# Row blocks transposed by DMA instead of TensorE, and the norm weight folded into W_in

**Trace summary.** The page is one execution under the profiler, slowest core; times in us unless marked ns, Lnnn a source line. Parts: engine busy times, 40 slices in busy tenths (PEclk is TensorE's granted clock), DMA queues, the critical chain, the costliest instruction groups (busy, mean ns, idle before and its releaser), DMA issues.

```text
span 528.9 us, 8320 instructions; the slowest of 8 cores (519.6 to 528.9 us)
## 1 busy us (share of the span) xinstructions
PE 424.4 (80%) x2312; PEld 197.8 (37%) x2312; DVE 396.7 (75%) x501; ACT 304.0 (57%) x440; POOL 257.0 (49%) x313
## 2 busy tenths in 40 slices
PE   1243677799887986979779889979979999999990
PEld 1111332334333432434334436434434446444440
DVE  1612599999999999989997766786775676687665
ACT  4002998998888998768775513335652543443322
POOL 4001478887867777766665722233330631233131
PEclk9995988889999999979989989999989999999996
DMA  8999723996965331233332340650133322322175
GB/s 220 168 150 208 207 88 99 194 181 130 197 178 193 119 100 64 91 108 120 119 116 90 130 168 19 193 172 34 76 120 120 102 81 81 101 80 81 40 251 213
DMA packets 28788, 68.72 MB, mean 130 GB/s; under 512 B 2403, under 2 KB 13667, under 8 KB 28726
## 3 DMA queue, kind: packets, MB, share of 16 engines
q1 hardware_dynamic: 17270, 55.07, 30.8%
q0 software_dynamic: 11472, 13.11, 17.2%
HBM read 63.64 MB, written 18.36 MB: 155 GB/s over the span
## 4 chain that ended last, share of the span: by engine, by line
PE 41%; DVE 23%; issue 13%; DMA 11%; ACT 5%; POOL 5%; DVEq 1%; POOLq 0%; ACTq 0%; SPq 0%
PE PG L294 13%; PE PO L461 9%; PE PA L294 9%; DVE WK L719 7%; DMA W_in<-a_w_in 5%; DMA XN<-x_p 3%; PE PR L319 3%; DVE WK L745 3%; DVE ST L752 2%; PE PO L272 2%; DVE WK L709 2%; DMA XR<-x_p 2%; DVE WK L783 2%; POOL HG L1063 2%; ACT L544 2%
## 5 line engine op out<-in xcount | busy, mean ns | idle before, releaser
L294 PE MATMUL PG<-UT,W_in 128*128 128x512 bf16 x512 | 126.8, 399 | 6.7 <-DVE WK L879 2.1
L294 PE MATMUL PA<-UT,W_in 128*128 128x512 bf16 x512 | 122.8, 396 | 10.7 <-DMA W_in<-a_w_in 10.7
L461 PE MATMUL PO<-W_out,HG 128*128 128x512 bf16 x464 | 104.9, 379 | 4.1 <-POOL HG L1063 3.7
L535 ACT ACTIVATE WK<-PG 128x1024 f32<-128x1024 f32 x32 | 32.8, 1024 | 96.6 <-PE PG L294 90.9
L719 DVE SCALAR_TENSOR_TENSOR WK<-PA,VT,WK 128x511 f32<-128x511 f32 (+2 forms) x96 | 71.7, 747 | 20.6 <-ACT WK L526 13.6
L294 PEld LDWEIGHTS PG<-UT,W_in 128*128 128x128 bf16 x512 | 51.3, 101 | 73.4 <-issue 18.5
L294 PEld LDWEIGHTS PA<-UT,W_in 128*128 128x128 bf16 x512 | 50.7, 101 | 70.0 <-issue 20.2
L703 DVE TENSOR_TENSOR UT<-PO,VT 128x1024 bf16<-128x1024 bf16 x30 | 36.5, 1216 | 40.1 <-PE PO L272 39.7
L1095 POOL COPY ST<-EXT 128x15 f32<-128x15 f32 x32 | 12.2, 384 | 111.1 <-ACT EXT L566 111.1
L461 PEld LDWEIGHTS PO<-W_out,HG 128*128 128x128 bf16 x464 | 44.3, 98 | 58.2 <-issue 7.7
L1079 POOL TENSOR_SCALAR XS<-XN,SS 128x1024 bf16<-128x1024 f32 x28 | 38.1, 1360 | 20.3 <-ACT SS L515 17.5
(11 more groups left out here) (170 smaller groups left out, 649.6 us busy)
## 6 DMA issues: line engine op xcount, KB each, us to landing
XR<-x_p SPq DMA_DIRECT2D x34, 512.0 KB, 4.6
XN<-x_p SPq DMA_DIRECT2D x30, 512.0 KB, 4.5
x_p<-XR SPq DMA_DIRECT2D x16, 512.0 KB, 3.0
y_p<-XR SPq DMA_DIRECT2D x16, 512.0 KB, 3.0
W_in<-a_w_in POOLq DMA_DIRECT2D x4, 1024.0 KB, 32.6
W_in<-b_w_in POOLq DMA_DIRECT2D x4, 1024.0 KB, 15.5
W_out<-a_w_out POOLq DMA_DIRECT2D x2, 1024.0 KB, 52.3
W_out<-b_w_out POOLq DMA_DIRECT2D x2, 1024.0 KB, 14.8
```

The costliest lines, as they stand in the source:

```text
L294: last = e.matmul((PG if half else PA)[:, ci, :], lhsT=W_in[l][:, k, m * 128:(m + 1) * 128], rhs=ut[:, k, :], start=(k == 0), stop=(k == N ...
L461: last = e.matmul(bank[:, half, :], lhsT=hg[:, k, s * 128:(s + 1) * 128], rhs=W_out[l][:, k, half * 512:(half + 1) * 512], start=(k == 0), ...
L535: e.activation(out=SG[t % 2], in_=PG[:, :, :], func=AF.Silu).then_inc(act_sil, 1)
```

**Starting point.**

- time, median of 3 runs: 528.66 us
- time of the profiled execution: 530.41 us
- its span on the slowest core: 528.9 us
- spans of the 8 cores: 519.6 to 528.9 us
- busy: TensorE, VectorE, ScalarE, GpSimd: 424.4, 396.7, 304.0, 257.0 us
- DMA, mean over the span: 130 GB/s
- landing of a 512 KB block of rows (XN), median: 4.5 us
- landing of a 1024 KB quarter of W_in, layer 0, median: 32.6 us

**Task.**

```python
def rmsnorm(x, g):
    xf = x.astype(jnp.float32)
    y = xf * lax.rsqrt(jnp.mean(xf * xf, axis=-1, keepdims=True) + EPS)
    return (y * g.astype(jnp.float32)).astype(x.dtype)

def recurrent_layer(x, conv_buf, h0, pos, g, w_in, conv_w, conv_b, w_r, b_r, w_i, b_i, lam, w_out):
    u = rmsnorm(x, g)
    xb, gate = jnp.split(u @ w_in, 2, axis=-1)
    xc, new_buf = causal_conv(xb, conv_buf, conv_w, conv_b)
    hs, hT = rg_lru(xc, h0, pos, w_r, b_r, w_i, b_i, lam)
    y = (hs.astype(x.dtype) * jax.nn.silu(gate)) @ w_out
    return x + y, new_buf, hT.astype(x.dtype)

def pool_layer(x, pool_buf, pos, g, w_in, w_grp, b_grp, scale, w_out):
    u = rmsnorm(x, g)
    xb, gate = jnp.split(u @ w_in, 2, axis=-1)
    ...
    y = (z * jax.nn.silu(gate)) @ w_out
    return x + y, ext[:, -P:]
```

**Modification.** For blocks 4 to 31 the transposes on TensorE and the evictions on VectorE are gone. Instead the sync engine issues one DMA transpose for each block, from XS (128x1024 bf16) straight into UT. The norm's weight is no longer multiplied into UT: VectorE multiplies it into W_in, in place, in eight passes (`gain`), one for each quarter of each layer's W_in. The first four blocks keep their TensorE transposes, with a plain copy into UT. ScalarE's `square` writes its unused output to other scratch space than XS, and GpSimd's `scale` waits for the DMA transpose of the block before.

```diff
         def pe(e):
             def transposes(b):
-                src = XS0[b] if b < 4 else XS[:, :]
-                dst = PT0[b] if b < 4 else POB
-                xs_ready(e, b)
-                if b >= 4:
-                    e.wait_ge(dve_ut, b)
-                    if outs_before(b - 4):
-                        e.wait_ge(dve_res, outs_before(b - 4))
+                e.wait_ge(dve_xs, b + 1)
...
             def inproj(t, ci, half):
...
                 if t % NP in (0, 2) and ci == 0:
-                    e.wait_ge(ld_win[l][t % NP + half], 16)
+                    e.wait_ge(dve_w, 4 * l + t % NP + half + 1)
                 if t % 4 == 0 and ci == 0 and half == 0:
-                    e.wait_ge(dve_ut, t + 4)
+                    if t:
+                        e.wait_ge(ld_ut, 16 * t)
+                    else:
+                        e.wait_ge(dve_ut, 4)
...
             def out(o):
...
                 if bank is PO:
-                    e.wait_ge(dve_ut, trs_before(o + LAG))
                     if o:
                         e.wait_ge(dve_res, 28 if o == NB - 1 else o)
...
             for t in range(2 * NP):
                 inproj(t, 0, 0)
                 inproj(t, 1, 0)
-                if t == 0:
-                    transposes(4)
                 sample(t)
...
-                for b in blocks(t)[-1:]:
-                    transposes(b)
...
         def act(e):
             def square(b):
...
                     e.wait_ge(ld_xn[b % 2], 16 * (b // 2 - 1))
-                    e.wait_ge(pe_tr, b)
-                e.activation(out=junk, in_=src[:, :], func=AF.Square, accum_out=SS[:, b % 4:b % 4 + 1]).then_inc(act_sq, 1)
+                    if b > 4:
+                        e.wait_ge(act_sq, b)
...
+                e.activation(out=junk(b), in_=src[:, :], func=AF.Square, accum_out=SS[:, b % 4:b % 4 + 1]).then_inc(act_sq, 1)
...
         def dve(e):
             def ut(b):
-                src = PT0[b] if b < 4 else POB
-                s = b % 4
                 e.wait_ge(pe_tr, b + 1)
-                if b >= 8:
-                    e.wait_ge(pe_g, 8 * (b // 4) - 8)
-                row = V_BNORM if b >= NP else V_ANORM
-                e.tensor_tensor(out=UT[(b // 4) % 2][:, :, s * 128:(s + 1) * 128], in0=src.rearrange("p (k t) -> p k t", t=128),
-                                in1=VT[:, :, row:row + 1].to_broadcast([128, NCH, 128]), op=ALU.mult).then_inc(dve_ut, 1)
+                e.tensor_copy(out=UT[0][:, :, b * 128:(b + 1) * 128], in_=PT0[b].rearrange("p (k t) -> p k t", t=128)).then_inc(dve_ut, 1)
+
+            def gain(l, j, half):
+
+                c0, row = half * D + j * 512, V_BNORM if l else V_ANORM
+                e.wait_ge(ld_win[l][2 * j + half], 16)
+                for k in range(NCH):
+                    w = W_in[l][:, k, c0:c0 + 512]
+                    last = e.tensor_scalar(out=w, in0=w, scalar1=vcol(k, row), scalar2=0.0, op0=ALU.mult, op1=ALU.add)
+                last.then_inc(dve_w, 1)
...
+            gain(0, 0, 0)
             for t in range(2 * NP):
                 if 0 < t <= NP:
                     vmul(t - 1)
                 if t < NP:
                     conv(t, 0)
-                    if t == 0:
-                        ut(4)
                     conv(t, 1)
+                    if t < 2:
+                        gain(0, t, 1 - t)
...
                 if 0 < t <= NP:
                     bterm(t - 1)
                     scan(t - 1)
-                for b in blocks(t)[-1:]:
-                    ut(b)
                 if 0 < t <= NP:
                     keep_h(t - 1)
+                if t == 1:
+                    gain(0, 1, 1)
+                if 9 <= t < 13:
+                    gain(1, (t - 9) // 2, (t - 9) % 2)
...
         def pool(e):
             def scale(b):
...
+                if b > 4:
+                    e.wait_ge(ld_ut, 16 * (b - 4))
+                else:
+                    e.wait_ge(pe_tr, 1)
                 e.tensor_scalar(out=XS[:, :], in0=XN[b % 2][:, :], scalar1=SS[:, b % 4:b % 4 + 1], scalar2=0.0,
                                 op0=ALU.mult, op1=ALU.add).then_inc(pool_xs, 1)
...
         def sp(e):
+            def transpose(b):
+                e.wait_ge(pool_xs, b - 3)
+                if b >= 8:
+                    e.wait_ge(pe_g, 8 * (b // 4) - 8)
+                s = b % 4
+                e.dma_start_transpose(out=UT[(b // 4) % 2][:, :, s * 128:(s + 1) * 128], in_=XS[:, :]).then_inc(ld_ut, 16)
...
                 elif t > NP + LAG + 1:
                     store(t - LAG - 2)
+                for b in blocks(t):
+                    transpose(b)
                 sample(t)
```

More of the change, by code:

```diff
@@ L129, in build_program, with junk @@
         VROWS = WK[0:16, 0:1024]
+        def junk(b):
+            if b < 4:
+                return XS0[b]
+            if b < 21:
+                return EXT[0][:, 31:543].bitcast(BF16)
+            if b < 24:
+                return WK[:, 7695:8207].bitcast(BF16)
+            return A2M[:, 0, :].bitcast(BF16)
         XSR = WK[0:TS, 0:1024]
@@ L179, in build_program @@
         ld_wgrp = sem("ld_wgrp")
+        ld_ut = sem("ld_ut")
         st_old = sem("st_old")
@@ L213, in build_program @@
         dve_ut = sem("dve_ut")
+        dve_w = sem("dve_w")
         dve_conv = sem("dve_conv")
@@ L245, in outs_before @@
             return min(max(t - LAG, 0), NB)
-        def trs_before(t):
-            return min(t + 5, NB) if t else 4
         def blocks(t):
             return (4, 5) if t == 0 else (t + 5,) if t + 5 < NB else ()
[L255 to L259, removed]
         def pe(e):
             def transposes(b):
-                src = XS0[b] if b < 4 else XS[:, :]
-                dst = PT0[b] if b < 4 else POB
-                xs_ready(e, b)
-                if b >= 4:
-                    e.wait_ge(dve_ut, b)
-                    if outs_before(b - 4):
-                        e.wait_ge(dve_res, outs_before(b - 4))
+                e.wait_ge(dve_xs, b + 1)
                 for k in range(NCH):
-                    last = e.transpose(out=dst[:, k * 128:(k + 1) * 128], in_=src[:, k * 128:(k + 1) * 128], identity=IDENTB[:, :])
+                    last = e.transpose(out=PT0[b][:, k * 128:(k + 1) * 128], in_=XS0[b][:, k * 128:(k + 1) * 128], identity=IDENTB[:, :])
                 last.then_inc(pe_tr, 1)
@@ L501, in square @@
                 src = XN0[b] if b < 4 else XN[b % 2]
-                junk = XS0[b] if b < 4 else XS[:, :]
                 if b < 4:
@@ L506, in square @@
                     e.wait_ge(ld_xn[b % 2], 16 * (b // 2 - 1))
-                    e.wait_ge(pe_tr, b)
-                e.activation(out=junk, in_=src[:, :], func=AF.Square, accum_out=SS[:, b % 4:b % 4 + 1]).then_inc(act_sq, 1)
+                    if b > 4:
+                        e.wait_ge(act_sq, b)
+                    if b == 21:
+                        e.wait_ge(dve_v, NP)
+                    elif b == 24:
+                        e.wait_ge(pe_s, 1)
+                    elif b > 27:
+                        e.wait_ge(act_fsq, b - 27)
+                e.activation(out=junk(b), in_=src[:, :], func=AF.Square, accum_out=SS[:, b % 4:b % 4 + 1]).then_inc(act_sq, 1)
             def rstd(b):
@@ L585, in final_square @@
                     e.wait_ge(pe_s, 1)
+                e.wait_ge(act_sq, min(o + 12, NB))
                 if f >= 4:
@@ L857, in samp_windows, with samp_ut @@
                     n += 1
-            def samp_ut(row, n):
+            def samp_ut(n):
                 e.wait_ge(pe_s, n)
-                e.tensor_tensor(out=U64[:], in0=PGBs, in1=VT[:, :, row:row + 1].to_broadcast([128, NCH, TS]),
-                                op=ALU.mult).then_inc(dve_s, 1)
+                e.tensor_copy(out=U64[:], in_=PGBs).then_inc(dve_s, 1)
             def samp_residual(n):
@@ L875, in sample @@
                 if t == 18:
-                    samp_ut(V_ANORM, 1)
+                    samp_ut(1)
                     e.wait_ge(pe_s, 2)
@@ L897, in sample @@
                 elif t == 26:
-                    samp_ut(V_BNORM, 9)
+                    samp_ut(9)
                 elif t == 27:
```

**Effect.** New time over old: 1.0355, so slower.

The changed kernel is slower: 549.14 us median of 4 runs against 528.66 us, a ratio of 1.0355 with a 95% interval of 1.0316 to 1.0394. The ratio leaves out executions in which the cores of one die ran at a lower granted clock, here one of 556.95 us; the other three took 548.2 to 549.7 us.

The account below looks back on a forecast made before the run. The prediction took VectorE to bound layer 0 (37.66 of 40 us busy) and TensorE layer 1 (39.51 of 40). Its terms, -17 - 7 + 9 + 5 = -10 us, gave 518 us, 80% range 504 to 542.

Parts of the forecast that it names:

- the evictions of layer 0 lie on the bound: Layer 0, 14 steady steps: VectorE's removed evictions of PT blocks to UT are on the bound, winning 14 x 1.2 = 17 us.
- The passes in steps 9 to 12: +9 us: Layer 0, steps 9 to 12: four added passes over W_in, about 2.2 us each, fall on the bound, costing 9 us.
- The start: +5 us: Start: four passes fall there, the first gate projection waits for one behind both convolutions, two lie in step 1; about +5 us.
- The transposes are hidden, 4 to 8 us each: DMA transposes into UT: hidden, as UT is read two steps after issue; 4 to 8 us against 10.9 us for XS.
- The strongest way to lose: Layer 0: transposes take some 15 us, GpSimd waits 4 us at each of about 14 steps; time ends near 565 us.
- Layer 1: -7 us: Layer 1: eleven blocks of transposes leave TensorE, which bounds it, winning 7 us; VectorE's part there was idle time anyway.

**Why the prediction was wrong.**

The forecast was 518 us (80% range 504 to 542), a win of 10 us; the kernel lost 3.55%, 18.8 us of 529. The main cause of the loss: VectorE's eight passes over W_in, together with the first DMA transpose, for which GpSimd stands still at the start. With the four passes over layer 1's W_in taken out the ratio to the kernel before fell from 1.0355 to 1.0163; with all eight out it was 1.0103; with all eight out and GpSimd's scaling moved back in its program, so that its stop for the first transpose fell from 16 to 19 us to 5 to 8 us, it was 1.0000 (0.9973 to 1.0027). And the main reason that nothing stood against this loss: the work taken off VectorE in layer 0 was not on the path. Below, "late" is how much later than in the kernel before ScalarE's SiLU of a step starts, as the mean of the eight cores of one profiled execution.

**The step that failed: the evictions of layer 0 lie on the bound, 14 x 1.2 = 17 us.** It was read from busy shares, VectorE at 37.66 us of 40. With the evictions of 13 steps cut from 1220 to 275 ns and nothing else changed, the kernel before became 0.65% slower (1.0039 to 1.0092). Part of VectorE's busy time was waiting inside instructions: behind the eviction a copy of two columns took 1.56 us in the median step, up to the end of GpSimd's gate product, and 0.16 us with the eviction cut, where it came ahead of that product. Behind the scan the next convolution needs ScalarE's tap, and the tap needs GpSimd's gate product to have read the buffer that it overwrites; from the end of the scan to the convolution it took 3.65 us in one step with the eviction in between, and 3.59 and 4.68 us in two steps without. What fills the gap now is a wait. The list of waits shows it, each on the slowest core from 60 to 310 us (total, times, longest; the convolution is L719, L720 or L722, the tap L526 or L525, GpSimd's gate product L1063, L1064 or L1068): first before, then with the evictions cut.

```profile
DVE WK L719 <- ACT WK L526: 3.6, 3, 2.1
ACT WK L526 <- POOL HG L1063: 2.7, 1, 2.7
```

```profile
DVE WK L720 <- ACT WK L526: 15.6, 6, 3.4
...
ACT WK L526 <- POOL HG L1064: 12.1, 9, 3.4
```

And in the changed kernel:

```profile
DVE WK L722 <- ACT WK L525: 16.2, 7, 3.7
...
ACT WK L525 <- POOL HG L1068: 14.8, 10, 3.0
```

VectorE waited for the tap 3.6 us before (0.4 to 3.6 on the eight cores), and 15 to 16 us with the evictions gone (10.7 to 19.3); the tap waited for GpSimd at most 2.7 us before and 12 to 15 us then (11.6 to 16.2). VectorE and GpSimd also hinder each other. VectorE's product of two SBUF inputs took 1.21 us where it came first and 3.42 us when GpSimd's product started 0.01 us ahead of it; GpSimd's took 2.36 us beside the eviction and 3.39 us when VectorE's product was ahead by 0.05 us. The eviction, with one input in PSUM, took 1.20 us beside GpSimd's 2.36. The Trainium skill, "SBUF — State Buffer", section "Who interferes with whom", says the same: a VectorE instruction with two SBUF inputs contends with a GpSimd instruction that reads SBUF, whichever comes first keeps the shared ports for its whole length, and one with at most one SBUF input, outside the two-port modes, does not contend; the trace agrees, with the numbers just given. So the eviction had a second use: it let GpSimd's product start first.

**The passes in steps 9 to 12: +9 us.** The price was right, the reason was not. A pass takes 5.9 us behind the scan, not 2.2, as GpSimd's two products run beside it, and 2.2 to 3.0 us where a run had it moved ahead of the scan. Against the kernel without these four passes the long ones lengthen a step by 1.2 to 3.1 us and the short ones by 1.2 to 3.4 us: it fits that the long one lies largely in the wait described above, and the short one wholly on the path. Taking all four out was worth 1.9%, 10.2 us.

**The start: +5 us.** This term was mis-sized: the changed kernel is 13.5 us late by step 3, and the ratios with only the layer 1 passes out (1.0163) and with the stop shortened and all passes out (1.0000) put the start at 1.6%, 8.6 us of the time. Two delays lie over each other, and the prediction saw only the passes. GpSimd has one buffer XS and may scale block 5 only when block 4 is transposed. SyncE's and GpSimd's timeline there:

```profile
45.85 1.12 POOL L1088 TENSOR_SCALAR XS<-XN,SS 128x1024 bf16<-128x1024 f32 x1 [10.98 <-ACT SS L514]
...
48.05 21.67 SPq L1223 DMA_TRANSPOSE UT<-XS  x2
...
67.28 1.12 POOL L1088 TENSOR_SCALAR XS<-XN,SS 128x1024 bf16<-128x1024 f32 x1 [17.31 <-DVE ST L726]
```

The view names VectorE's L726, which ended at 67.1, but the scaling waits for nothing on VectorE; it waits for the transpose, issued at 48.05 and landed at 67.2. On five of the eight cores the view names the transpose itself, with waits of 16.9 to 19.0 us. The landing is the longest of the four transposes from 40 to 100 us:

```profile
DMA to landing us min/median/max: 3.0/3.2/19.1
```

While GpSimd stood, its square and cast for step 1 did not run, and TensorE's gate matmuls of step 1 waited 7.82 us for the cast. The passes are the other delay: TensorE waited for them 34.1 us in three places at the start.

```profile
PE PG L292 <- DVE W_in L706: 23.0, 2, 18.1
...
PE PA L292 <- DVE W_in L706: 11.1, 1, 11.1
```

Much of these waits was covered: at the place of the 11.1 us the kernel before waits 10.7 us for the load of W_in itself. With the later scaling in both, step 3 was 13.8 us late with the passes and 4.0 us without. Removing only the stop gained 0.3%, within the noise; shortening it with the passes gone gained 1.0%.

**The transposes are hidden, 4 to 8 us each.** For most of them this held: the median landing is 3.7 us. It failed for the first one (18.0 to 20.7 us on the eight cores) and for three more in layer 0. On the slowest core, the landings from 100 to 285 us and GpSimd's waits for XS from 60 to 310 us:

```profile
DMA to landing us min/median/max: 3.1/4.7/12.6
```

```profile
POOL XS L1088 <- DMA UT<-XS: 7.0, 3, 3.1
```

The three, issued there at 108.4, 122.2 and 152.3 us, took 12.3, 12.6 and 12.0 us (7.8 to 13.7 on the eight cores). Each began 8 to 10 us after the issue of two loads of layer 1's weights (99.1, 113.0 and 144.0 us), which take some 15 us to land; that these loads slow it is an inference that no run tested. GpSimd waited 1.8 to 3.1 us for each, and the chain of work that ended last runs through all three. The strongest way to lose, some 15 us and a GpSimd wait of 4 us at each of 14 steps, came in this weaker form, at three steps. (Its price there, near 565 us, is also under its own terms: 14 x 4 us on 518 give 574.)

**Layer 1: -7 us.** The sign was right and the size too small: 12.2 us came back between steps 17 and 27. More than half of it, 7.1 us, came in steps 21 and 24 (15.6 to 12.9 and 18.3 to 13.9 us), where the work on the sample tokens lies. In step 24 of the kernel before, VectorE's eviction waits for TensorE's transposes ahead of the sample's last operations, and TensorE's sample output then waits for those:

```profile
387.36 1.23 DVE L703 TENSOR_TENSOR UT<-PO,VT 128x1024 bf16<-128x1024 bf16 x1 [1.79 <-PE PO L272]
...
393.37 5.30 PE L371 MATMUL PG<-W_out,U 128*64 128x512 bf16 x16 [2.74 <-DVE WK L839]
```

The same sixteen matmuls in the changed kernel:

```profile
414.78 3.61 PE L369 MATMUL PG<-W_out,U 128*64 128x512 bf16 x16 [0.22 <-DVE WK L842]
```

The prediction had called VectorE's part of layer 1 idle time; as a share it was, but in this step VectorE's order of work set TensorE's. How much of the 12.2 us comes from this and how much from the freed TensorE was not separated.

**What stays open.** In the run without passes and with the shortened stop, layer 0 ends 12.3 us late (step 17), and layer 1 wins all of it back. 4.0 us of the 12.3 lie in the first three steps, where GpSimd still waits 4.6 to 7.6 us for the first transpose. Another 2.8 us came from step 4 to 5: on the slowest core GpSimd stood 3.91 us there for a transpose that took 13.1 us, and TensorE's gate matmuls waited 3.51 us for the cast behind it.

```profile
110.40 2.13 POOL L1081 TENSOR_SCALAR XS<-XN,SS 128x1024 bf16<-128x1024 f32 x1 [3.91 <-DMA UT<-XS]
```

About 4 us would answer to the missing evictions, if they cost here what cutting them cost in the kernel before (4.1 us by step 17). No run separated these parts.

**What to carry to other kernels.**

An engine that is busy 94% of a stage need not bound it: ask what its next instruction behind the removed one waits for, and whether its long instructions are long by themselves or because another engine holds them up; cutting the suspected work to an eighth in the old kernel tests that before anything is rewritten. Work that is folded from many small steps into a few large ones (here a norm weight into a weight matrix) must find a place off the path: as evictions of 1.2 us it cost layer 0 nothing that cutting them could win, and as eight passes, 38.2 us in all, it cost 2.5%, 13 us. A single buffer between a producer and a DMA is safe only at the DMA's slowest landing: here 18 to 21 us at the start and 8 to 14 us three times in layer 0, against a median of 3.7 us.

**What the runs showed of the hardware.**

- A DMA transpose of 128x1024 bf16 from SBUF to SBUF landed in 3.0 us at best and 3.7 us in the median, in 18.0 to 20.7 us on the eight cores at the start, and in 7.8 to 13.7 us three times in layer 0, each time with weight loads on the way. SyncE was occupied 1.24 to 1.45 us by most, and 5.76 us by the first. The 28 transposes added 29568 packets and 7.34 MB to the queue (46838 less 17270 packets), so 1056 packets of about 250 bytes each.
- VectorE's multiply of 512 columns of bf16 by a column of factors in place took about 0.34 us by the profile's rows, eight of them back to back 2.18 us, and one up to 2.49 us where GpSimd's products ran beside it.
- VectorE's copy of two columns from SBUF took 0.16 us ahead of GpSimd's product, and 1.56 us (medians of 16 steps) beside it, shown as busy time of VectorE.
- Which of two instructions waits on VectorE and GpSimd was decided by 0.01 to 0.05 us, and a step of layer 0 came out one microsecond longer or not by it.
- The sample's sixteen output matmuls took 5.30 us when TensorE had stood 2.74 us ahead of them, at a granted clock of 0.68 over these 5.30 us (part of it at the lower of the two levels, 1.2 GHz), and 3.61 us at 1.00 when it had stood 0.22 us.
